# Forgetting attention: blocks 0 and 1 of two pairs before blocks 2 and 3 are normed, and gate sums as key rows instead of the exponential's bias

**Profiler page.** The page is one execution under the profiler, slowest core; times in us unless marked ns, Lnnn a source line. Parts: engine busy times, 40 slices in busy tenths (PEclk is TensorE's granted clock), DMA queues, the critical chain, the costliest instruction groups (busy, mean ns, idle before and its releaser), DMA issues.

```text
span 3897.6 us, 60050 instructions; the slowest of 8 cores (3879.5 to 3897.6 us)
## 1 busy us (share of the span) xinstructions
PE 3472.8 (89%) x19128; PEld 1658.3 (43%) x19128; DVE 1475.2 (38%) x2505; ACT 1821.7 (47%) x3192; POOL 838.6 (22%) x1084
## 2 busy tenths in 40 slices
PE   3898999997888989999939989999969888899996
PEld 1454344443444434444415534444434444344442
DVE  4664541433433335223146635324243332442312
ACT  2667431331698863223127764313218889532220
POOL 1453221213100013112125623212130000221211
PEclk9898999998899999999969979999979999999998
DMA  7334055553110113567564421555521002054654
GB/s 187 70 79 71 9 76 73 76 90 52 15 16 11 15 22 51 74 104 129 71 152 82 90 47 26 76 72 76 73 34 17 12 12 34 1 73 72 114 81 87
DMA packets 138413, 245.83 MB, mean 63 GB/s; under 512 B 19328, under 2 KB 21376, under 8 KB 138112
## 3 DMA queue, kind: packets, MB, share of 16 engines
q0 software_dynamic: 94176, 171.48, 31.1%
q1 hardware_dynamic: 43936, 70.50, 6.5%
HBM read 368.17 MB, written 19.92 MB: 100 GB/s over the span
## 4 chain that ended last, share of the span: by engine, by line
PE 76%; ACT 6%; issue 5%; DVE 5%; DMA 4%; POOL 2%; SPq 1%; ACTq 0%; DVEq 0%; POOLq 0%
PE pb L1110 22%; PE pb L1100 22%; PE pb L876 9%; PE pb L1087 5%; PE pb L1050 4%; PE pb L1063 3%; ACT scrB L1252 2%; PE pb L1040 2%; DMA mixT_s<-scrF 2%; PE pb L903 2%; PE pb L959 1%; DVE hT_s L1414 1%; ACT rl_s L1209 1%; DVE scrF L1426 1%; DMA outT<-scrF 1%
## 5 line engine op out<-in xcount | busy, mean ns | idle before, releaser
L1100 PE MATMUL pb<-hT_s,wr_s 128*128 128x512 bf16 x4096 | 892.2, 380 | 3.5 <-DMA wr_s<-wall 3.5
L1632 POOL DMA_DIRECT2D wr_s<-wall x575 | 308.3, 536 | 2018.5 <-PE pb L1110 758.2
L1100 PEld LDWEIGHTS pb<-hT_s,wr_s 128*128 128x128 bf16 x4096 | 401.5, 98 | 491.6 <-issue 14.0
L1363 ACT ACTIVATE scrB<-pb 128x512 bf16<-128x512 f32 x512 | 304.6, 597 | 568.2 <-PE pb L1100 549.2
L1252 ACT ACTIVATE scrB<-pb,small_s 128x512 bf16<-128x512 f32 x960 | 526.9, 632 | 51.8 <-PE pb L1066 23.0
L1110 PE MATMUL pb<-mixT_s,wr_s 128*128 128x512 bf16 x2048 | 461.6, 379 | 0.0
L1110 PE MATMUL pb<-u2hi_s,wr_s 128*128 128x512 bf16 x2048 | 455.1, 379 | 1.0 <-DMA wr_s<-wall 1.0
L1369 ACT ACTIVATE scrB<-pb 128x512 bf16<-128x512 f32 x128 | 76.4, 597 | 777.0 <-DVE hT_s L1617 776.7
L1087 PE MATMUL pb<-scrB,u2hi_s 128*128 128x512 bf16 x960 | 330.9, 347 | 79.1 <-ACT scrB L1252 65.8
L1617 DVE CAST hT_s<-pb 128x512 bf16<-128x512 f32 x128 | 82.5, 686 | 726.9 <-PE pb L1110 726.9
L1110 PEld LDWEIGHTS pb<-u2hi_s,wr_s 128*128 128x128 bf16 x2048 | 200.3, 98 | 243.1 <-issue 2.1
(11 more groups left out here) (179 smaller groups left out, 4112.0 us busy)
## 6 DMA issues: line engine op xcount, KB each, us to landing
wr_s<-wall POOLq DMA_DIRECT2D x575, 256.0 KB, 3.9
mixT_s<-scrF SPq DMA_DIRECT2D x192, 128.0 KB, 2.4
outT<-scrF SPq DMA_DIRECT2D x64, 256.0 KB, 3.9
u2hi_s<-wall POOLq DMA_DIRECT2D x63, 256.0 KB, 6.0
xT_s<-xT SPq DMA_DIRECT2D x4, 2048.0 KB, 23.0
xT_s<-xT SPq DMA_DIRECT2D x32, 256.0 KB, 5.7
mixT_s<-wall POOLq DMA_DIRECT2D x16, 256.0 KB, 8.3
u2hi_s<-rtab SPq DMA_DIRECT2D x32, 128.0 KB, 3.8
```

Of the source, the lines that this page charges most:

```text
L1100: ins = pe.matmul(pb[:], lhsT=wu[:, k, :], rhs=hT[:, k, bsl(b)], start=k == 0, stop=k == 7)
L1363: act.activation(out=r[:], in_=at("up", *k)[:], func=AF.Relu).then_inc(*M.at("relu", tuple(k)))
L1632: pool.dma_start(out=buf[slot], in_=wall_d[wall_idx[unit]]).then_inc(*M.at(f"w_{slot}", n, 16))
```

**Starting point.**

- median of 3 runs: 3897.79 us (3895.85 to 3899.86)
- the profiled execution: 3899.15 us
- its span, slowest core (4): 3897.6 us (cores 3879.5 to 3897.6)
- TensorE busy: 89%
- ScalarE busy: 47%
- VectorE busy: 38%
- GpSimd busy: 22%
- granted TensorE clock, mean of the core: 0.953

**Task.**

```
h = rmsnorm(x, g_pre_mix)
q, k, v, f_logit, mq = split(h @ w_in_fox)          # 768 | 768 | 768 | 12 | 256
c = cumsum(log_sigmoid(f_logit + b_forget))         # over the 2048 tokens, one per head
s[t, j] = q_t . k_j / 8 + c[t] - c[j]               # causal: j <= t
self_out = softmax(s) @ v
x = x + rmsnorm(concat(self_out, memory_attention(mq)) @ w_out, g_post_mix)
```

**Patch.** The forgetting stage begins with query blocks 0 and 1 of pair 0 and then of pair 1, which need only blocks 0 and 1 of the tokens. What the prologue did for blocks 2 and 3 stands in a table `side` and is spread between the tiles of these four blocks. Pairs 0 and 1 then do blocks 2 and 3, and pairs 2 to 5 follow as before. To free the buffers that these steps used to share, the tails take slots in `mixT` (`TS`), the squares and roots too (`JS`, `NZ`), two roots of the down projection move from PSUM to SBUF (`down_rstd`), five weights of the stage get slots of their own (`FOXW`), and the gate logits and sums come in two halves of 1024 tokens.

The gate sums no longer enter as a bias. The key buffer gets four rows besides its 64 of k: -c[j] as a bf16 value and two remainders, and ones for c[t]; the query buffer has -1 in three rows and c[t] in the fourth. SyncE copies the rows from `tab`, and the scores contract over 68 rows. VectorE makes the three key rows of a block from the f32 sums (`key_rows`). The columns `dcol`, the sums `carry` and the clearing of the key buffers are gone. ScalarE, not VectorE, evicts k and v of blocks 0 and 1 of pair 0.

```diff
+FOXW = {("q", 0): ("X2",), ("k", 1): ("X3",), ("v", 1): ("N0",), ("q", 1): ("N1",), ("mq", 0): ("N2",), ("mq", 1): ("X3",),
+        ("k", 0): ("W0", "W1", "W2"), ("v", 0): ("W0", "W1", "W2")}
...
+    blocks = [(p, 2 * i + j) for i in range(2) for p in range(2) for j in range(2)]
+    blocks += [(p, qb) for p in range(2, 6) for qb in range(NBLK)]
+    fills = {(0, 0): [("k", 1, 0), ("k", 1, 1)], (0, 1): [("v", 1, 0), ("v", 1, 1)],
+             (1, 0): [("k", 0, 2), ("v", 0, 2)], (1, 1): [("k", 0, 3), ("v", 0, 3)],
...
+        P.take(TS if gi == 3 and l < layers[-1] and b >= 2 else FS, key, (xt_sem(gi, b, oc), (s, l, gi, b, oc)))
...
+        forget(0)
+        forget(1)
+        tails2(0)
+        block("k", 0)
+        P.add("fsum", s, 0)
+        tails2(1)
+        block("k", 1)
+        tails2(2)
+        frow(0)
+        block("v", 0)
+        frow(1)
+        tails2(3)
+        block("v", 1)
         block("q", 0)
         block("q", 1)
+        for c0 in pairs:
+            squares(2, c0)
+        side = {
+            (0, 0): [(sums, 2)] + [(tail,) + tuple(t) for t in tails[1]],
+            (0, 1): [x for c0 in pairs for x in ((P.add, "nout", s, l, 0, 2, c0), (squares, 3, c0))],
+            (1, 0): [(sums, 3)] + [(P.add, "nout", s, l, 0, 3, c0) for c0 in pairs],
+            (1, 1): [(forget, 2), (forget, 3), (P.add, "fsum", s, 1), (frow, 2), (frow, 3)],
+        }
...
-                        ins = pe.matmul(sc[:, 0:wd], lhsT=at("kx", s, p)[:, hh, tsl(kt)], rhs=qx(("qx", s, p, qb))[:, hh, BLK - wd:BLK],
+                        ins = pe.matmul(sc[:, 0:wd], lhsT=at("kx", s, p)[0:68, hh, tsl(kt)], rhs=qx(("qx", s, p, qb))[0:68, hh, BLK - wd:BLK],
...
-                    bias = dcol[:, kt, 2 * p + hh:2 * p + hh + 1] if m == "f" else 0.0
-                    act.activation(out=pt[:, 0:wd], in_=at("fs", s, i)[:, 0:wd], func=AF.Exp, bias=bias, scale=0.125).then_inc(
+                    act.activation(out=pt[:, 0:wd], in_=at("fs", s, i)[:, 0:wd], func=AF.Exp, scale=0.125).then_inc(
...
+            def key_rows(s, g):
+
+                w.wait_ge("drow", (s, g))
+                dve.scalar_tensor_tensor(out=krest, in0=at("rb", s, g)[0:12, :], scalar=-8.0, in1=drow[:, bsl(g)],
+                                         op0=ALU.mult, op1=ALU.subtract).then_inc(*M.at("krow", (s, g, 0)))
+                w.wait_ge("krow", (s, g, 0))
+                dve.tensor_copy(out=kmid[:, bsl(g)], in_=krest).then_inc(*M.at("krow", (s, g, 1)))
+                w.wait_ge("krow", (s, g, 1))
+                dve.tensor_tensor(out=klow[:, bsl(g)], in0=krest, in1=kmid[:, bsl(g)], op=ALU.subtract).then_inc(
+                    *M.at("krow", (s, g, 2)))
...
-                    for i in range(2):
-                        pool.memset(buf[f"KX{i}"][64:128, :, :], 0.0).then_inc(*M.at("fset", (s, "k0", i)))
...
+                    if s == 0:
+                        pool.memset(kone, 1.0).then_inc(*M.at("kone", 0))
...
-                    w.wait_ge("xt_pool", (k[0], 0, 3, 3, 7))
-                    pool.memset(z[64:128, :], 0.0).then_inc(*M.at("fqz", tuple(k)))
+                    pool.memset(z[:].bitcast(BF)[64:96, :], -1.0).then_inc(*M.at("fqz", tuple(k)))
...
+                    for p in range(2):
...
+                            sp.dma_start(out=at("kx", s, p)[64:68, hh, bsl(g)], in_=tab[r:r + 97:32, bsl(g)]).then_inc(
+                                *M.at(f"dk{p}_{g}", s, 16))
```

More of the change, by code:

```diff
@@ L247, in fox_stream @@
 def fox_stream():
-    stream, tiles = [], []
[L250 to L274, removed]
@@ L507, in forget, with frow, squares, sums @@
         def forget(b):
-            if b == 0:
-                P.take(AB, ("fl", s), ("fadd", s))
+            if b % 2 == 0:
+                P.take(P4, ("fl", s, b // 2), ("fadd", (s, b // 2)))
             P.add("fl", s, b)
             if b == 3:
-                P.weight(W4, ("f", l, 0), s, ("fl", s))
-        P.add("fset", s)
-        drain(8)
-        forget(0)
-        forget(1)
-        block("k", 0)
-        block("k", 1)
-        norm(s, l, 0, [2])
-        drain(8)
-        block("v", 0)
-        block("v", 1)
-        norm(s, l, 0, [3])
+                P.weight(W3, ("f", l, 0), s, ("fl", (s, 1)))
+        def frow(g):
+            P.take(P4, ("rb", s, g), ("drow", (s, g)), ("krow", (s, g, 0)))
+            P.add("frow", s, g)
+        def squares(b, c0):
+            for c in (c0, c0 + 1):
+                P.take(JS, ("nsq", s, l, 0, b, c), ("nss", (s, l, 0, b, c)))
+            P.add("nsq", s, l, 0, b, c0)
+        def sums(b):
+            P.take(P4, ("nss", s, l, 0, b), ("nrs", (s, l, 0, b, "ln")))
+            P.take(NZ, ("nrs", s, l, 0, b), ("nout", (s, l, 0, b, 7)))
+            for c0 in range(0, 8, 2):
+                P.add("nss", s, l, 0, b, c0)
+        pairs = range(0, 8, 2)
+        tails = [late[8 * i:8 * i + 8] for i in range(2)]
+        late.clear()
+        def tails2(i):
+            for k in (2 * i, 2 * i + 1):
+                tail(*tails[0][k])
+        P.add("fset", s)
         for i in range(3):
@@ L527, in fox @@
             P.add("fqz", s, i)
-        forget(2)
-        forget(3)
-        block("k", 2)
-        block("k", 3)
-        P.take(AB, ("tb", s), ("carry", (s, NT - 2)))
-        P.take(AB, ("db", s), ("dcol", s))
-        P.add("fsum", s)
-        block("v", 2)
-        block("v", 3)
-        for g in range(NBLK):
-            P.take(P4, ("rb", s, g), ("drow", (s, g)))
-            P.add("frow", s, g)
+        forget(0)
[3 more added lines that the diff above has]
+        P.add("fsum", s, 0)
@@ L629, in mlp @@
                 P.holder[spot] = (("tst", (s, l, 3, 2 * half + b, 7)),)
+                if half == 1 and l < layers[-1]:
+                    P.holder[spot] = (("drs", (s, l, half, b, "exp")),)
             early = []
@@ L747, in build_once @@
         rl = sb("rl_s", [128, BLK], F32)
+        rest = sb("rest_s", [128, BLK], F32)
         for i in range(8):
```

233 lines of the change are left out of this document (144 added, 89 removed).

**Outcome.** The edit saved 2.7% of the run time.

The changed kernel takes **3797.88 us** (median), the kernel before, measured beside it, 3898.82: a ratio of 0.9734, 95% interval 0.9711 to 0.9756. It is faster by 2.7%, 101 us; predicted were 3769 us and 3.3%.

The account below looks back on a forecast made before the run. Bounds: a prologue with little TensorE work, then attention with TensorE and ScalarE nearly even. Per sequence 27.8 + 58 + 331.4 = 417.2 instead of 481.5 us; twice 64.3 off 3899.15, median 1.4 lower, gives 3769, range 3715 to 3830.

Parts of the forecast that it names:

- the reading of the waits: TensorE's 8.4 us of waits for exponentials, taken as what shorter ones give back: 4.7 us each in pairs 2, 3.
- the start: Per sequence, from the end of the down projection to the first score: 27.8 us instead of 81.6.
- the early blocks: Blocks 0 and 1 of pairs 0 and 1, from the first score to their end: 58 us per sequence.
- the rest: From the end of pair 1's block 1 to the last head: 380.2 us less 18.3, 2.5 and 28, 331.4.
- The key rows: Three VectorE operations of 12x512 for each block in the start, taken at 2.4 us a block with their waits.
- The exponential: Without a bias column each tile saves 0.10 us of ScalarE: 28 us per sequence, bounds 14 and 42.
- two fills fewer: Behind the early blocks, two projection fills fewer per sequence: 2.5 us less.
- The tails' root in SBUF: Tails' multiply reads its root from SBUF, kept at 0.742 us; by the skill's contention rule the total would be 3777.
- TensorE is the pace: Rival, chance 0.22: early blocks take 68 instead of 58 us, exponentials give 18 instead of 28; 3809 us.
- Both give more: Rival, chance 0.15: early blocks take 50 us, exponentials give 40; 84 us less per sequence, 3730 us.
- early blocks eat the gain: Rival, chance 0.04: VectorE's queue runs dry and full in turn, the four blocks take 120 us; 3893 us.
- Slower: Rival, chance 0.09: scores over 68 rows cost 0.2 us on each of 480 tiles, 74 of 96 us seen; 3917 us.

**Why the prediction was nearly right.**

The mechanism held but for one step, the reading of the waits, and both parts of the change pay. The sum was 14.5 us per sequence too good: the start 0.7 better than forecast, the early blocks 3.0 worse, the rest 12.2 worse.

**The start** was placed within a microsecond (27.1 against 27.8), and the run with memsets shows that it was for the right reason: GpSimd's first add, taken to move by 14.0 us with the memsets, moved by 14.5, and the first score with it. The key rows cost 3.3 and 2.0 us for the first two blocks, 5.2 where 2 x 2.4 was taken. VectorE's operations on 12 partitions in block 0, GpSimd's adds beside them, and the third operation in block 1, with no add beside it:

```profile
950.40 0.68 DVE L1561 SCALAR_TENSOR_TENSOR rest_s<-pb,tab_s 12x512 f32<-12x512 f32 x1 [1.38 <-ACT tab_s L1379]
950.45 2.67 POOL L1707 TENSOR_TENSOR xT_s<-xT_s,mixT_s 128x512 f32<-128x512 f32 x2
...
951.18 0.81 DVE L1564 CAST tab_s<-rest_s 12x512 bf16<-12x512 f32 x1
...
952.09 1.57 DVE L1566 TENSOR_TENSOR tab_s<-rest_s,tab_s 12x512 bf16<-12x512 f32 x1
...
955.45 0.68 DVE L1566 TENSOR_TENSOR tab_s<-rest_s,tab_s 12x512 bf16<-12x512 f32 x1
```

**The early blocks** at 61.0 instead of 58: the step was a share (81%) guessed from pair 2. The window shows VectorE busy 42.9 us and ScalarE 40.1, where 46 and 38 were summed, and TensorE 53.4, where 47 was. The sum had no room for the granted clock, 0.92 here. What was named as the cause of the waits, VectorE's in-order queue, is shown by the run that took four adds from it (57.7).

**The exponential** is the step that failed, in its size. The prediction took "4.7 each, as the waits come to about that per pair", and 7.4 in the last pair, 28 in all. Measured is 19.8 per sequence, of which 0.8 in the early blocks: 3.0, 3.0, 2.5 in pairs 2 to 4 where 4.7 was taken, 5.7 in the last where 7.4 was, 4.8 in the late blocks of pairs 0 and 1 where 6.6 was. That is 9.0 of the 12.2 missing. A wait for an exponential was read as time that a shorter one gives back. The runs show otherwise: with exponentials a third shorter 4.3 of the 6.2 us of waits remain, and with finer projections pair 3 kept its length. By the timeline all twelve waits stand behind heads' ends, where Ln and Exp of the sum lie on ScalarE ahead of the next exponentials; that they are made there was not tried by itself. The window said it more plainly than the waits: TensorE was busy 63.9 of 71.6. The other 3.2 us show in the run with the bias back, whose exponentials are as long as before. Its late blocks of pairs 0 and 1 take 106.1 us by the ends of heads, against 106.3 before, so that of the 2.5 taken for "two fills fewer" only 0.2 came (the clock, 0.71 from 1068 to 1074 in that run, has a part in it); and its last pair takes 52.8 against 52.0, at a clock of 0.94 instead of 1.00.

**The tails' root in SBUF** was priced at nothing. Of the 32 multiplies with such a root 31 kept their 0.73 to 0.75 us, so the 8 us that the prediction worked out from the rule, "some 0.5 us (1.25 less 0.742) for each of eight GpSimd adds", did not come as slower multiplies. One took 1.75 us, in the second sequence: it is the only one that started inside a residual add of GpSimd's, 0.1 us behind its start (the add, and the multiplies there by duration, shortest, median, longest):

```profile
2810.10 1.31 POOL L1707 TENSOR_TENSOR xT_s<-xT_s,mixT_s 128x512 f32<-128x512 f32 x1 [0.27 <-POOL scrF L1751]
```

```profile
L1484 DVE SCALAR_TENSOR_TENSOR mixT_s<-hT_s,cst_s,smallb_s x16: 740/746/1752, 940.0 to 2822.7; 128x512 f32<-128x512 bf16 x16
```

Where the multiply came first, others paid. The timeline of VectorE, and then of GpSimd, in block 0 of pair 0, and GpSimd's adds of the kernel before by duration:

```profile
966.72 1.41 DVE L1484 SCALAR_TENSOR_TENSOR mixT_s<-hT_s,cst_s,small_s 128x512 f32<-128x512 bf16 x2
968.30 1.50 DVE L1492 TENSOR_TENSOR xT_s<-xT_s,mixT_s 128x512 f32<-128x512 f32 x1 [0.17 <-DVE mixT_s L1484]
```

```profile
963.74 1.27 POOL L1707 TENSOR_TENSOR xT_s<-xT_s,mixT_s 128x512 f32<-128x512 f32 x1 [3.67 <-DVE mixT_s L1484]
...
967.67 1.58 POOL L1707 TENSOR_TENSOR xT_s<-xT_s,mixT_s 128x512 f32<-128x512 f32 x1 [2.66 <-DVE mixT_s L1484]
```

```profile
L1646 POOL TENSOR_TENSOR xT_s<-xT_s,scrF x128: 1252/1261/1282, 427.5 to 3475.8; 128x512 f32<-128x512 f32 x128
```

A GpSimd add beside a cast from PSUM takes 1.27 us, and before, with the root in PSUM, none took more than 1.28. One that starts inside such a multiply takes 1.58, and the VectorE add behind it 1.50 instead of 0.69. Two pairs of this kind come in each sequence: 1.6 us of VectorE, less than the 2.2 that the sum had for four adds at 1.25. The Trainium skill ("SBUF — State Buffer", Who interferes with whom) calls the port pair that VectorE and GpSimd share an exclusive lock, and lets the order of issue decide who is blocked. The trace agrees both ways round: 1.58 us for the add behind a multiply, 1.75 for the multiply behind an add.

**The rivals.** "TensorE is the pace" (3809) was half right: the early blocks fell between 58 and 68, the exponentials (19.8) near its 18, and the floor in pairs 2 to 4 is TensorE's; its lumps are not the reason. "Both give more" and "early blocks eat the gain" fell. "Slower" fell for 68 rows and stands for 64, 3920 us. On that the Trainium skill ("TensorEngine Tiling (Array Packing)", Key Properties) has the engine drain when the tiling mode changes. The traces agree as far as they go: 0.32 us to the next matmul from a score over 64 rows, 0.22 from one over 68; a drain as such is in no row.

**What to carry to other kernels.**

The waits of the busiest engine for another do not tell what a faster other engine gives back; the window's idle time of the busiest engine bounds it, and a run that cuts the other engine's work far below need shows the floor. Look first at what a chain must clear, such as GpSimd's memsets, before it can start at all: 14 us of them were 15 us of the start. Keep a matmul's rows out of the 64-row form if its neighbours use all 128: four rows more can be free, and here they were worth 122 us.
